# Reciprocal roots of the last stage's norms: a power on GpSimd instead of Ln and Exp on ScalarE

## What was changed

The Ln and Exp of both norms of the MLP are dropped from ScalarE. GpSimd raises the same 128x1 column to the power -0.5 in place, with a tensor of -0.5 as the exponent. Its instructions are placed after the 22 weight loads (the five tiles of the head) and after the last product of each block (the others).

```diff
+        mhalf = at("mhalf", [128, 4], F32, CON_O + 2016)
...
+                e.memset(mhalf[:], -0.5).then_inc(s_mhalf, 1)
...
             def f_pool(e):
+                def front_rstd(T):
+                    c = T % 8
+                    e.wait_ge(s_var, T + 1)
+                    e.tensor_tensor(out=ssF[:, c:c + 1], in0=ssF[:, c:c + 1], in1=mhalf[:, 0:1], op=ALU.pow).then_inc(s_rstd, 1)
+
+                def final_rstd(g):
+                    j = g % 4
+                    e.wait_ge(s_varE, g + 1)
+                    e.tensor_tensor(out=ssE[:, j:j + 1], in0=ssE[:, j:j + 1], in1=mhalf[:, 0:1], op=ALU.pow).then_inc(s_rstdE, 1)
 
                 e.wait_ge(s_wdnc, 32)
                 e.wait_ge(s_pte, len(uses))
                 for i in range(NCH):
                     e.dma_start(out=Wdn[:, i, :], in_=wdn_s[i * 128:(i + 1) * 128, :]).then_inc(s_wd, 16)
+                e.wait_ge(s_mhalf, 1)
+                for T in range(HEAD):
+                    front_rstd(T)
                 for u in range(NB * NCH):
...
+                    if i == NCH - 1:
+                        fr = fronts_of(b)
+                        if fr:
+                            front_rstd(fr[0])
+                        for j in range(4):
+                            final_rstd(4 * b + j)
+                            if j + 1 < len(fr):
+                                front_rstd(fr[j + 1])
...
             def f_scalar(e):
                 def square(T):
...
                     e.activation(out=xn2[T % 2][:], in_=x1[:, T % NX1, :], func=AF.Square, accum_out=ssF[:, c:c + 1]).then_inc(s_sq, 1)
-                    e.wait_ge(s_var, T + 1)
-                    e.activation(out=ssF[:, c:c + 1], in_=ssF[:, c:c + 1], func=AF.Ln).then_inc(s_ln, 1)
-                    e.wait_ge(s_ln, T + 1)
-                    e.activation(out=ssF[:, c:c + 1], in_=ssF[:, c:c + 1], func=AF.Exp, scale=-0.5).then_inc(s_rstd, 1)
...
                     e.activation(out=junkF[:], in_=x1[:, g % NX1, :], func=AF.Square, accum_out=ssE[:, j:j + 1]).then_inc(s_sqE, 1)
-                    e.wait_ge(s_varE, g + 1)
-                    e.activation(out=ssE[:, j:j + 1], in_=ssE[:, j:j + 1], func=AF.Ln).then_inc(s_lnE, 1)
-                    e.wait_ge(s_lnE, g + 1)
-                    e.activation(out=ssE[:, j:j + 1], in_=ssE[:, j:j + 1], func=AF.Exp, scale=-0.5).then_inc(s_rstdE, 1)
```

More of the change, by code:

```diff
@@ L172, in build_program @@
         s_ptf, s_pte = sem("b_ptf"), sem("b_pte")
+        s_mhalf = sem("w_mhalf")
         s_yst = [sem("d_yst%d" % i) for i in range(2)]
@@ L767, in mlp @@
             s_wup = [sem("f_wup%d" % i) for i in range(3)]
-            s_outp, s_x1, s_sq, s_var, s_ln, s_rstd, s_xn = (sem("f_" + n) for n in ("outp", "x1", "sq", "var", "ln", "rstd", "xn"))
+            s_outp, s_x1, s_sq, s_var, s_rstd, s_xn = (sem("f_" + n) for n in ("outp", "x1", "sq", "var", "rstd", "xn"))
             s_tr, s_h2T, s_edge = sem("f_tr"), sem("f_h2T"), sem("f_edge")
             s_up, s_ctr, s_cnv, s_silu, s_aT = sem("f_up"), sem("f_ctr"), sem("f_cnv"), sem("f_silu"), sem("f_aT")
-            s_down, s_res, s_sqE, s_varE, s_lnE, s_rstdE, s_yn = (sem("f_" + n) for n in ("down", "res", "sqE", "varE", "lnE", "rstdE", "yn"))
+            s_down, s_res, s_sqE, s_varE, s_rstdE, s_yn = (sem("f_" + n) for n in ("down", "res", "sqE", "varE", "rstdE", "yn"))
             HEAD = 5
@@ L955, in transposed, with final_square @@
                     e.activation(out=mixT[:, :, T * 128:(T + 1) * 128], in_=pt[:].rearrange("p (k m) -> p k m", k=KC), func=AF.Copy).then_inc(s_h2T, 1)
-                def final_rstd(g):
+                def final_square(g):
                     j = g % 4
@@ L993, in f_scalar @@
                     for j in range(4):
-                        final_rstd(4 * b + j)
+                        final_square(4 * b + j)
                         if j < len(fr):
```

## The program it belongs to

```python
def rmsnorm(x, g, eps=EPS):
    y = x * lax.rsqrt(jnp.mean(x * x, axis=-1, keepdims=True) + eps) * g

# per sequence: x is (4096, 1024)
h = rmsnorm(x, g_mix); z = h @ w_in                 # 1024 -> 2048
mixed = concat(rmsnorm(diff_attention(q, k, v)), fourier_mix(u))
x = x + mixed @ w_out
h = rmsnorm(x, g_ffn)                               # "front" norm of the last stage
gate, val = split(centred_dwconv(h @ w_up))         # 1024 -> 2 x 2816
x = x + (silu(gate) * val) @ w_down                 # 2816 -> 1024
return rmsnorm(x, g_final)                          # "final" norm of the last stage
```

## Where the time went without the edit

| | |
|---|---|
| time, median of 3 runs | 2546.03 us (2542.8 to 2798.42) |
| the profiled execution: its time / span of its slowest core | 2545.22 us / 2543.7 us |
| PE, ACT, DVE, POOL busy | 95%, 67%, 51%, 12% of the span |
| chain of waits, share of the span | PE 85%, ACT 8%, issue 3%, DVE 2% |
| a chunk's product on GpSimd (128x512) | 1274 ns, x176 |
| one Ln or one Exp of a norm on ScalarE (128x1) | 203 ns |
| table loads on ScalarE from 1500 us on | 15, 1283 ns each |
| 16 up-projection matmuls in mid-block, in the chain of waits | 1.78 us |

### Profiler output for the unedited kernel

The page is one execution under the profiler, slowest core; times in us unless marked ns, Lnnn a source line. Parts: engine busy times, 40 slices in busy tenths (PEclk is TensorE's granted clock), DMA queues, the critical chain, the costliest instruction groups (busy, mean ns, idle before and its releaser), DMA issues.

```text
span 2543.7 us, 56675 instructions; the slowest of 8 cores (2536.0 to 2543.7 us)
## 1 busy us (share of the span) xinstructions
PE 2427.1 (95%) x20560; PEld 1623.2 (64%) x20560; DVE 1309.3 (51%) x2808; ACT 1694.5 (67%) x2137; POOL 306.6 (12%) x304
## 2 busy tenths in 40 slices
PE   5999799999999999999999899999999999999997
PEld 2445466666666666666666584857676675858484
DVE  2454444434443444434443584756666574848483
ACT  3443699999999999999999553545444453535352
POOL 1111000000000000000000130312212130303030
PEclk9999899999999999999999899999999999999999
DMA  9998900000000000022210441424233332424141
GB/s 169 142 145 85 116 10 14 12 12 14 12 12 14 14 12 12 12 53 51 85 43 2 148 145 66 158 83 142 100 132 110 112 122 104 146 82 146 64 150 42
DMA packets 126877, 196.63 MB, mean 77 GB/s; under 512 B 74704, under 2 KB 87632, under 8 KB 125264
## 3 DMA queue, kind: packets, MB, share of 16 engines
q1 hardware_dynamic: 75008, 163.63, 20.5%
q0 software_dynamic: 51600, 29.36, 9.8%
HBM read 191.39 MB, written 44.56 MB: 93 GB/s over the span
## 4 chain that ended last, share of the span: by engine, by line
PE 85%; ACT 8%; issue 3%; DVE 2%; DMA 1%; ACTq 0%; DVEq 0%; POOL 0%; POOLq 0%
PE pc L607 15%; PE pc L900 12%; PE pa L889 9%; PE pc L889 9%; PE pb L590 8%; PE pb L889 8%; PE pa L590 8%; ACT Eb L663 7%; PE pc L299 6%; PE pa L859 2%; PE pb L859 2%; PE pt L618 2%; PE pa L319 1%; PE pb L319 1%; DMA mixT<-w_in 1%
## 5 line engine op out<-in xcount | busy, mean ns | idle before, releaser
L607 PEld LDWEIGHTS pc<-VA,Eb 128*128 128x128 bf16 x8192 | 539.7, 98 | 219.0 <-issue 22.7
L607 PE MATMUL pc<-VA,Eb 128*128 128x129 bf16 x8192 | 646.4, 221 | 6.6 <-issue 2.8
L663 ACT ACTIVATE Eb<-pb,colb 128x1024 bf16<-128x1024 f32 x512 | 569.9, 1113 | 31.0 <-PE pb L590 24.3
L663 ACT ACTIVATE Eb<-pa,colb 128x1024 bf16<-128x1024 f32 x512 | 569.6, 1113 | 26.4 <-PE pa L590 18.1
L850 POOL TENSOR_TENSOR aT<-tgv 128x512 bf16<-128x512 f32 x176 | 223.9, 1274 | 829.5 <-ACT tgv L970 813.6
L590 PE MATMUL pa<-Qp,KT 128*128 128x512 bf16 x1024 | 304.5, 378 | 16.5 <-ACT Eb L663 7.9
L590 PE MATMUL pb<-Qp,KT 128*128 128x512 bf16 x1024 | 304.3, 378 | 16.3 <-ACT Eb L663 11.9
L900 PE MATMUL pc<-Wdn,aT 128*128 128x512 bf16 x1408 | 309.1, 379 | 6.6 <-DVE x L1054 5.5
L889 PE MATMUL pc<-mixT,wup 128*128 128x258 bf16 (+1 forms) x1920 | 242.1, 278 | 20.1 <-ACT mixT L955 10.0
L900 PEld LDWEIGHTS pc<-Wdn,aT 128*128 128x128 bf16 x1408 | 136.7, 98 | 168.5 <-issue 8.4
L889 PE MATMUL pa<-mixT,wup 128*128 128x258 bf16 (+1 forms) x1920 | 240.4, 277 | 0.0
(11 more groups left out here) (159 smaller groups left out, 2451.3 us busy)
## 6 DMA issues: line engine op xcount, KB each, us to landing
wup<-wup_s SPq DMA_DIRECT2D x176, 512.0 KB, 3.8
xt<-x SPq DMA_DIRECT2D x32, 512.0 KB, 8.2
x<-x SPq DMA_DIRECT2D x32, 512.0 KB, 3.6
y<-x SPq DMA_DIRECT2D x32, 512.0 KB, 2.6
wup_s<-w_up POOLq DMA_DIRECT2D x16, 704.0 KB, 16.5
y_s<-Yb SPq DMA_DIRECT2D x64, 128.0 KB, 1.7
Y<-y_s SPq DMA_DIRECT2D x16, 512.0 KB, 6.5
wdn_s<-w_down POOLq DMA_DIRECT2D x2, 2816.0 KB, 63.5
```

The source lines that it names most:

```text
L607: ins = e.matmul(acc_ap(idx), lhsT=Eb[:, si % 3, c, j * 128:(j + 1) * 128], rhs=VA[:, kt, h, :], start=(opens and idx % 3 == 0), stop=(clo ...
L663: e.activation(out=Eb[:, si % 3, :, :].rearrange("p c n -> p (c n)"), in_=ps[:, 0:1024], func=AF.Exp, bias=colb[:, h, a + 28:a + 29], scal ...
```

## On the chip

About level: a run takes 0.42% more time than it did.

The changed kernel took 2553.9 us (median of 9 runs, lowest 2551.05) against 2546.03 us (median of 9 runs beside it), 7.9 us more; the ratio is 1.0042, with a 95% interval of 1.0028 to 1.0056. The medians take in slow runs (three of the nine of the kernel before, one of the changed kernel's, in which four cores had a granted clock of 0.86 to 0.87 instead of 0.99), the ratio leaves them out, and by the ratio the change costs 10.7 us.

What follows compares the result with a forecast made beforehand. The prediction took the MLP to be bound by TensorE. 2546.0 us plus 10.5 in the head minus 4.4 at the block ends gave 2552; a possibly better clock led to 2550 us, between 2532 and 2562.

Steps and rivals of the forecast that it cites:

- a better clock there: At the six block ends: the shorter pause may keep TensorE's clock up at some, taking 2552 us to 2550.
- The powers wait behind the weight loads: In the head: the first power stands behind GpSimd's 22 weight loads, TensorE waits about 8.6 us; 10.5 us lost in all.
- Ln, Exp and table loads beside a busy TensorE buy nothing: On ScalarE: most of the removed 203 ns Ln and Exp and 1283 ns table loads runs beside busy TensorE, gaining nothing.
- The power itself costs little: On GpSimd: a power takes well under 1.27 us, replacing about 0.7 us; the last tile's tail hardly moves.
- The six block ends give 4.4 us: At six block ends: the last transposed tile's copy starts 0.74 us earlier, without Ln and Exp ahead; 4.4 us gained.
- Its other way out, the clock staying up at all six ends: At all six block ends the shorter pause keeps the clock up: 18 us less, 2534 us; no separate chance given.

## Looking back

### Why the prediction was nearly right, and what it missed

The main cause of the loss is the place of the head's five powers: GpSimd takes its instructions in the order written, and they stand behind the issue of 22 weight loads, which takes 11.67 us. The head of the MLP (its first five tiles) went from 19.7 to 31.3 us in the mean of the cores, and the eight blocks of 512 rows behind it gave back 3.7 us. On the slowest core of the profiled executions, which makes the kernel's time, they gave back nothing (1092.8 us in both), while its head grew by 11.6 us. With the first three of these powers moved ahead of the loads and among them, and all others kept, the head took 19.4 us and the kernel 0.9995 times the time before (0.9985 to 1.0004), against 1.0042 for the change.

The prediction was 2550 us, from a sum of +10.5 us in the head, -4.4 us at the block ends and about -2 us for a better clock there. The head came out as foreseen, 1 us above. That the blocks, with 3.7 us in the mean, came out near the 4.4 is luck: a gain at their starts that was larger than forecast and a loss that was not forecast nearly cancelled.

- **The powers wait behind the weight loads: right in mechanism and size.** Forecast were 8.6 us of pause, 2.6 us of lower clock behind it and 0.7 us regained for the last tiles. On core 0, counted from the first weight load, the first transposition came 9.3 us later than before, the stretch from it to the second took 6.7 us instead of 3.9, and 0.6 us was regained after the third: +11.5 us. The Trainium skill, "GPSIMD Engine Reference", section "When to use GPSIMD", says that descriptors of a DMA issued by GpSimd are generated on its own cores; the trace agrees, with 11.67 us of GpSimd's time for 22 loads and the first power 0.07 us behind them.
- **Ln, Exp and table loads beside a busy TensorE buy nothing: right.** ScalarE's busy time fell by 45 us, and what came of it lies in the waits at the six block ends. The Trainium skill, "ScalarE: Activation LUTs", section "What ACT_TABLE_LOAD costs", gives about 1283 ns for one load; the trace has the same 1283 ns, and all 15 loads after 1500 us are gone in the changed kernel.
- **The power itself costs little: right.** It takes 547 ns, and from the scaled sum to VectorE's multiplication passes 0.80 us instead of 0.69. That is off TensorE's path except in the head and the tail.
- **The six block ends give 4.4 us: mis-sized, and half of the story.** The pause for the last transposed tile did shrink by 0.85 us, to 0.8 us. But from a block's first matmul to its second chunk TensorE needed 1.41 us less (5.34 instead of 6.75, in the mean of six ends on eight cores), 8.5 us in all: the clock was low at 24 of 48 block starts instead of 32 of 48, and for less time there. The prediction had the clock as a possibility and gave it 2 us; it was worth about 3.4. Its other way out, the clock staying up at all six ends for 18 us, had too high a price: before, a start took 7.4 us at the low clock and 5.4 at the full one, so with 32 of 48 low about 8 us were to be had.
- **A term was missing: the weights come late.** TensorE is sooner through a block's first three chunks and asks for the fourth chunk's weights 12.6 us after the block's first matmul instead of 14.1. Their load is issued after 7.5 us instead of 7.7, since in SyncE's queue it stands behind two loads of x, of which the second waits for the previous block's last store. It also takes longer to land, 5.2 us instead of 4.7 in the mean, up to 7.4. TensorE's waits for these weights and for the convolution at the same chunk cost 4.3 us in the mean of the cores, 6.7 on the worst, where nothing was lost before. The wait for VectorE ahead of the blocks also grew by 0.4 us in all (8.5 instead of 8.1). So the 8.5 us won at the starts shrank to the 3.7 us that the blocks gave. The prediction looked at what waits for ScalarE at the block ends, and not at what would end last once that wait was shorter.

With the head's first powers ahead of and among the loads and a block's first three weight loads issued ahead of its x loads, the waits for weights vanished on all cores, the blocks took 1081.8 us instead of 1092.4, and the kernel 2535.58 us, ratio 0.9957 (0.9943 to 0.9972). The same order of the loads in the kernel before left its blocks at 1092.2 us. So the power on GpSimd is worth about 11 us here, once no queue holds back what it brings. Of the 10.6 us that the blocks then gain, 9.1 (6 times 1.51) lie in the six shorter starts. The last block's start, which is not among the six, gives 1.0 us (3.98 instead of 5.00), and the next chunks of the blocks, up to the seventh, 1.3 in all; against this 0.9 us is lost elsewhere. What decides at which block starts the clock is low was not settled.

### What to carry to other kernels

Moving a small operation to an idle engine puts it into that engine's queue: look at what stands ahead of it there, DMA issues above all, at the moment when somebody waits for the result. An engine that is 12% busy can be blocked for 12 us just when it counts. And when a wait on the critical path gets shorter, ask which transfer will be the next to come last, for its place in a queue may have been harmless only because of the old wait. Here the transfer had 1.7 us in hand in the mean before the change (needed after 14.1 us, issued after 7.7 and 4.7 on its way), and none after it.

### What the runs showed of the hardware

- A power of a 128x1 column on GpSimd takes 547 ns, more than Ln and Exp of the same column on ScalarE together (203 ns each). A product of 128x512 on GpSimd takes 1275 ns.
- Issuing one 256 KB load from GpSimd keeps it busy for 0.53 us, while the load lands 13.3 us after its issue (median of the 22). The Trainium skill, "Perfetto Trace Analysis", section "DMA Instruction — SWDGE (GPSIMD)", says that the profile's end of such an instruction is the end of descriptor generation and not of the transfer; the trace agrees with these two numbers.
- Two pauses of TensorE of 1.35 and 0.8 us, with 1 us of matmuls between them, were followed by the lower clock in some block starts and not in others of the same trace: in the changed kernel's trace the next sixteen matmuls took 3.06 us at 1596.07 us (granted clock 0.50, that is 1.2 GHz, from 1596 to 1598 us), and 1.96 us at 2282.34 us (1.00, 2.4 GHz, from 2282 to 2284 us).
- A load of 512 KB in the SyncE queue landed 3.7 us after its issue when it stood ahead of two loads of x of the same size, and 5.4 us after it when it stood right behind them (means of 48 block starts in each of two runs that differ in nothing else; the other cores' loads moved as well).
